# Stick-breaking attention: four steps of score banks, suffix sums two steps behind the scores

## Time and profile before

| | |
|---|---|
| time, median of 3 runs | 1660.34 us (1656.33 to 1660.93) |
| profiled execution | 1661.12 us, its span 1659.4 us |
| TensorE busy | 1567.6 us (94%) |
| VectorE busy | 1299.8 us (78%) |
| ScalarE busy | 714.2 us (43%) |
| stick-breaking stage | 196.9 to 276 us of the span |

### The profile page before, as it was taken

The page is one execution under the profiler, slowest core; times in us unless marked ns, Lnnn a source line. Parts: engine busy times, 40 slices in busy tenths (PEclk is TensorE's granted clock), DMA queues, the critical chain, the costliest instruction groups (busy, mean ns, idle before and its releaser), DMA issues.

```text
span 1659.4 us, 23597 instructions
## 1 busy us (share of the span) xinstructions
PE 1567.6 (94%) x8133; PEld 1384.9 (83%) x8133; DVE 1299.8 (78%) x2634; ACT 714.2 (43%) x1124; POOL 399.6 (24%) x332
## 2 busy tenths in 40 slices
PE   5899877888899999999999999999999999999996
PEld 3687655667899999999999999998888888888885
DVE  6665366737678999999999999837888888888888
ACT  4222374335333343434466776634333333333333
POOL 0000001141413333232312222202333333333330
PEclk9899889898999999999999999999999999999998
DMA  8573300004668878878979899879999999999992
GB/s 315 207 275 143 127 0 1 26 0 175 235 205 273 276 250 275 281 252 261 311 238 316 322 317 315 320 267 321 343 354 359 348 362 346 360 351 355 354 354 95
DMA packets 176963, 426.83 MB, mean 257 GB/s; under 512 B 15168, under 2 KB 99280, under 8 KB 172112
## 3 DMA queue, kind: packets, MB, share of 16 engines
q1 hardware_dynamic: 139984, 291.14, 50.2%
q0 software_dynamic: 36864, 134.23, 23.3%
HBM read 372.88 MB, written 52.43 MB: 256 GB/s over the span
## 4 chain that ended last, share of the span: by engine, by line
PE 71%; DVE 1%; issue 0%; ACT 0%; DVEq 0%; ACTq 0%
PE ps_y L1888 10%; PE ps_y L1892 10%; PE ps_y L1890 10%; PE ps_u L1107 10%; PE ps_u L1105 10%; PE ps_u L1106 10%; PE ps_g L1600 5%; PE ps_q L1287 1%; PE ps_q L1289 1%; PE ps_q L1288 1%; PE ps_s L1299 1%; DVE y_scaled L1863 0%; DVE row L1870 0%; PE ps_u L1912 0%; DVE y_row L1184 0%
## 5 line engine op out<-in xcount | busy, mean ns | idle before, releaser
L1105 PE MATMUL ps_u<-h_hi,u_hi 128*128 128x384 f32 x1024 | 349.4, 341 | 1.7 <-DVE u_lo L1095 1.7
L1107 PE MATMUL ps_u<-h_hi,u_lo 128*128 128x384 f32 x1024 | 345.1, 337 | 0.0
L1106 PE MATMUL ps_u<-h_lo,u_hi 128*128 128x384 f32 x1024 | 345.0, 337 | 0.0
L1767 ACT CAST v_hi<-v_raw 128x1024 fp32r<-128x1024 f32 x128 | 134.7, 1052 | 327.4 <-issue 324.8
L1164 POOL DMA_INDIRECT row<-in_v,row_index x128 | 176.6, 1380 | 401.8 <-DVE y_row L1184 307.0
L1164 POOL DMA_INDIRECT row<-in_u_rows,row_index x128 | 151.9, 1186 | 450.7 <-DVE row_dots L1171 378.6
L1824 DVE TENSOR_TENSOR v_lo<-v_raw,v_hi 128x1024 fp32r<-128x1024 f32 x128 | 160.6, 1255 | 103.3 <-ACT v_hi L1767 103.3
L1888 PE MATMUL ps_y<-v_hi,w_hi 128*128 128x512 f32 x768 | 237.4, 390 | 0.0
L1892 PE MATMUL ps_y<-v_hi,w_lo 128*128 128x512 f32 x768 | 236.5, 389 | 0.0
L1890 PE MATMUL ps_y<-v_lo,w_hi 128*128 128x512 f32 x768 | 236.5, 389 | 0.0
L1095 DVE TENSOR_TENSOR u_lo<-u_raw,u_hi 128x1024 fp32r<-128x1024 f32 x128 | 166.5, 1307 | 80.3 <-ACT u_hi L1088 80.2
(11 more groups left out here) (287 smaller groups left out, 2352.7 us busy)
## 6 DMA issues: line engine op xcount, KB each, us to landing
u_raw<-in_u SPq DMA_DIRECT2D x128, 512.0 KB, 5.0
v_raw<-in_v SPq DMA_DIRECT2D x128, 512.0 KB, 6.0
w_ada<-in_w_ada SPq DMA_DIRECT2D x24, 1024.0 KB, 6.4
activations<-u_act SPq DMA_DIRECT2D x128, 192.0 KB, 5.1
gate_tiles<-g_tile SPq DMA_DIRECT2D x12, 2048.0 KB, 9.1
gates<-gate_tiles SPq DMA_DIRECT2D x32, 768.0 KB, 8.9
act<-activations SPq DMA_DIRECT2D x128, 192.0 KB, 6.4
w_proj<-in_w_proj SPq DMA_DIRECT2D x16, 512.0 KB, 4.0
```

The lines of the kernel that those rows point to most:

```text
L1105: pe.matmul(out, self.hi[n][:, k], hi, start=(k == 0), stop=False)
L1106: pe.matmul(out, self.hi[n][:, k], lo, start=False, stop=False)
L1107: last = pe.matmul(out, self.lo[n][:, k], hi, start=False, stop=(k == KD - 1))
```

```diff
--- before.py
+++ after.py
@@ -601,7 +601,7 @@
         sb = lambda n, s, d=F32: ctx.enter_context(nc.sbuf_tensor(n, s, d))
         pb = lambda n, s: ctx.enter_context(nc.psum_tensor(n, s, F32))
         sem = lambda n: ctx.enter_context(nc.semaphore(n))
-        ND, ZB, RING = SB_HEADS // 2 * TB, 3, 3
+        ND, IN_FLIGHT, RING, LAG = SB_HEADS // 2 * TB, TB, 3, 2
         place = lambda d: (d // TB, TB - 1 - d % TB)
         width = lambda s: T - s * P
         copies = lambda s: 2 if s >= 2 else 1
@@ -609,11 +609,12 @@
         hi = [sb(f"softplus_hi{s}", [P, copies(s), 2, width(s)], F32R) for s in range(TB)]
         lo = [sb(f"softplus_lo{s}", [P, copies(s), 2, width(s)], F32R) for s in range(TB)]
         w = [sb(f"sb_weights{s}", [P, copies(s), 2, width(s)]) for s in range(TB)]
-        ps_z = [pb(f"ps_z{n}", [P, 2, T]) for n in range(ZB)]
+        ps_z = [pb(f"ps_z{s}", [P, 2, T if s < 2 else width(2)]) for s in range(TB)]
+        scores_of = lambda s: ps_z[s][:, :, 0:width(s)]
         ps_o = [pb(f"ps_o{n}", [P, T]) for n in range(2)]
         z_done, mag_done, ez_done, lz_done = sem("z_done"), sem("mag_done"), sem("ez_done"), sem("lz_done")
         soft_done, hi_done, lo_done, suffix_done = sem("soft_done"), sem("soft_hi_done"), sem("soft_lo_done"), sem("suffix_done")
-        w_done, o_done, o_kept = sem("w_done"), sem("o_done"), sem("o_kept")
+        half_done, w_done, o_done, o_kept = sem("half_done"), sem("w_done"), sem("o_done"), sem("o_kept")
         block = ctx.enter_context(nc.Block())
 
         SCALAR_AT = [1, 2, 3, 8, 8, 9, 9, 10]
@@ -630,14 +631,17 @@
         def _(pe):
             def scores(d):
                 p, s = place(d)
-                if d >= ZB:
-                    pe.wait_ge(w_done, d - ZB + 1)
+                if d >= IN_FLIGHT:
+                    pe.wait_ge(w_done, d - IN_FLIGHT + 1)
                 for e in range(2):
                     r = slice(64 * e, 64 * e + 64)
-                    pe.matmul(ps_z[d % ZB][:, e, s * P:T], t16[r, SBK + p, s * P:(s + 1) * P], t16[r, SBQ + p, s * P:T],
-                              start=True, stop=True)
+                    last = pe.matmul(scores_of(s)[:, e], t16[r, SBK + p, s * P:(s + 1) * P], t16[r, SBQ + p, s * P:T],
+                                     start=(e == 0 or s < 2), stop=True, skip_group_check=True)
+                    if e == 0 and s >= 2:
+                        last.then_inc(half_done, 1)
+                        pe.wait_ge(half_done, p * 2 + TB - s)
                 for e in range(2):
-                    last = pe.matmul(ps_z[d % ZB][:, e, s * P:(s + 1) * P], keep["ident_b"][:], keep["future"][:],
+                    last = pe.matmul(scores_of(s)[:, e, 0:P], keep["ident_b"][:], keep["future"][:],
                                      start=False, stop=True, skip_group_check=True)
                 last.then_inc(z_done, 1)
 
@@ -648,7 +652,7 @@
                     for s2 in range(s, TB):
                         sums = keep["neg_tri_r" if s2 == s else "neg_ones_r"][:]
                         for part in (hi, lo):
-                            last = pe.matmul(ps_z[d % ZB][:, e, s2 * P:T], sums, part[s2][:, p % copies(s2), e],
+                            last = pe.matmul(scores_of(s)[:, e, (s2 - s) * P:], sums, part[s2][:, p % copies(s2), e],
                                              start=False, stop=(s2 == TB - 1 and part is lo), skip_group_check=True)
                 last.then_inc(suffix_done, 1)
 
@@ -663,12 +667,12 @@
                                          w[s][:, p % copies(s), e], start=(s == 0), stop=(s == TB - 1))
                 last.then_inc(o_done, 1)
 
-            for d in range(ND + 2):
+            for d in range(ND + LAG + 1):
                 if d < ND:
                     scores(d)
-                if 1 <= d <= ND:
-                    suffix(d - 1)
-                if d > TB and d % TB == 1:
+                if LAG <= d < ND + LAG:
+                    suffix(d - LAG)
+                if d > TB and d % TB == LAG:
                     outputs(d // TB - 1)
 
         @block.scalar
@@ -678,23 +682,23 @@
                 act.wait_ge(suffix_done, d + 1)
                 if p >= copies(s):
                     act.wait_ge(o_done, p - copies(s) + 1)
-                act.activation(w[s][:, p % copies(s)], ps_z[d % ZB][:, :, s * P:T], ACT.Exp).then_inc(w_done, 1)
+                act.activation(w[s][:, p % copies(s)], scores_of(s), ACT.Exp).then_inc(w_done, 1)
 
             act.preload_act_table_set("natural_log_exp_and_others")
-            for d in range(ND + 1):
+            for d in range(ND + LAG):
                 if d < ND:
                     p, s = place(d)
                     x = soft[:, d % RING, :, 0:width(s)]
                     act.wait_ge(z_done, d + 1)
                     if d >= RING:
                         act.wait_ge(lo_done, d - RING + 1)
-                    act.activation(x, ps_z[d % ZB][:, :, s * P:T], ACT.Abs).then_inc(mag_done, 1)
+                    act.activation(x, scores_of(s), ACT.Abs).then_inc(mag_done, 1)
                     act.wait_ge(mag_done, d + 1)
                     act.activation(x, x, ACT.Exp, scale=-1.0).then_inc(ez_done, 1)
                     act.wait_ge(ez_done, d + 1)
                     act.activation(x, x, ACT.Ln, bias=1.0).then_inc(lz_done, 1)
-                if d >= 1:
-                    weights(d - 1)
+                if d >= LAG:
+                    weights(d - LAG)
                 for n in range(operands.SCALAR_STEPS):
                     if SCALAR_AT[n] == d:
                         operands.scalar_step(act, n)
@@ -710,7 +714,7 @@
                 x = soft[:, d % RING, :, 0:width(s)]
                 c = p % copies(s)
                 dve.wait_ge(lz_done, d + 1)
-                dve.scalar_tensor_tensor(x, ps_z[d % ZB][:, :, s * P:T], 0.0, x, ALU.max, ALU.add).then_inc(soft_done, 1)
+                dve.scalar_tensor_tensor(x, scores_of(s), 0.0, x, ALU.max, ALU.add).then_inc(soft_done, 1)
                 dve.wait_ge(soft_done, d + 1)
                 if p >= copies(s):
                     dve.wait_ge(suffix_done, TB * (p - copies(s) + 1))
```

## The result

| | before | after |
|---|---|---|
| time, median of 4 runs | 1660.42 us (1656.33 to 1660.93) | 1651.1 us (1649.87 to 1652.47) |
| span of the profiled execution | 1659.4 us | 1650.7 us |
| first product of the scores starts | 196.85 us | 194.81 us |
| stick-breaking stage, from there to the last product with the values | 79.5 us | 73.1 us |

The ratio of the times is 0.9956, with a 95% interval of 0.9936 to 0.9976. That is 4.0 to 10.6 us off 1660.42 us.

A forecast was written before the change was run, and what follows sets the result against it. A circle of waits between engines, with no engine full, was taken to bound the 79.1 us stage. Of 17.5 us wait, 4, 2 and 1.5 were subtracted, leaving 10 off 1660.3: 1650.3 us; predicted 1650.5, range 1645 to 1657.

The forecast's parts named there:

- a circle of waits: Stick-breaking stage: ScalarE's softplus, VectorE's low part, TensorE's suffix sums and ScalarE's weights wait in turn, 25.8, 17.5 and 19.8 us.
- ready in most steps: With one more step between, TensorE finds the low part and ScalarE the suffix sums ready; some of 17.5 us wait stays.
- The sum behind it: Stage gain: 17.5 - 4 - 2 - 1.5 = 10 us, to about 69 us; later stages only start earlier.
- 4 us at the fill and the end: Part of TensorE's 17.5 us wait that remains at the fill and the last step, where nothing can overlap: 4 us.
- 2 us between wide and narrow steps: Part of TensorE's wait that remains because wide and narrow steps alternate: 2 us.
- The second heads' waits in the shared banks: Eight new waits of TensorE on itself in the shared banks, adding 1.5 us to the stage.
- The strongest way to the other side: TensorE's clock falls from 0.81 to say 0.65, 60.5 us become 75: 1660 to 1663 us; chance of slower 0.07.

## Why the prediction was right, and where its sum was off

**The cause.** The gain comes from the lag of two steps together with a fourth step in flight. With the lag alone put back to one step the stick-breaking stage took 89.35 us instead of 73.1, and with three steps in flight instead of four 97.4 us; before the change it took 79.5 us. With the banks laid out as in the change, neither half of it helps without the other. With three steps in flight, TensorE's scores waited 17.8 us in 13 steps for ScalarE's weights to free a slot, with or without TensorE's wait on itself in the shared banks. Both together cut TensorE's wait for VectorE's low part from 17.5 to 7.8 us. What a lag of two does with the three full slots of the kernel before was not measured.

**The bound.** It was said that no engine fills the stage, that a circle of waits sets it, and that TensorE would then find the low part, and ScalarE the suffix sums, ready in most steps. That holds. TensorE waits for the low part 6 times instead of 11, and ScalarE for the suffix sums 3 times instead of 8, for 10.4 us instead of 19.8. The engines' busy times stayed at 60.8, 52 and 48 us for TensorE, ScalarE and VectorE, and the whole gain of 6.4 us is idle time of TensorE (18.7 to 12.3 us).

**The time.** 1650.5 us was predicted and 1651.1 us measured. The sum behind it was 10 us off the stage, and the stage gave 6.4. In the profiled executions another 2.04 us of the 8.7 lie before the stage, in code that the change does not touch, and nothing was forecast there. Over eight traces, one of each kernel, the stage's first product starts between 194.63 and 195.24 us in the four kernels with a lag of two, and between 196.12 and 197.41 us in the four with a lag of one; what moves it was not found. So the close hit is partly chance. The interval of the measured gain, 4.0 to 10.6 us, holds both 6.4 and 10.

**The terms that were mis-sized.**

- What stays of TensorE's wait for the low part was taken as 4 us at the fill and the end plus 2 us between wide and narrow steps. It is 7.8 us, 2.8 of them ahead of the very last suffix sums. So this wait gave 9.7 us and not 11.5.
- The second heads' waits in the shared banks were taken as 1.5 us. The scores of the narrow steps took 4.9 us more of TensorE's time, since the two heads of such a step had run at the same time in two banks and now follow one another. With the lag of two, the explicit wait lies mostly beside the path: with it taken out, 1.8 of the 4.9 us went, and the stage took 72.6 us, 0.5 us less. What the other 3.1 us cost the stage is not shown. With a lag of one the stage in this layout is 9.9 us longer than before the change, and 7.3 us longer without the explicit wait.
- The suffix sums were taken as unchanged. At the higher granted clock they kept TensorE busy for 29.8 us instead of 33.6, 3.8 us less.
- A wait that was not in the sum: the products with the values wait 3.5 us for the weights instead of 1.1 us. ScalarE now reaches a step of the linear attention 2.7 us before VectorE has made its input, and the weights of the last block stand behind it.

With all scores together 4.7 us longer, 3.8 us less for the suffix sums, 9.7 us less wait for the low part and 2.4 us more wait for the weights leave 6.4 us, apart from smaller terms on both sides.

**The strongest way to the other side** was a lower granted clock once the pauses close. It went the other way: from 0.81 to 0.88. In the trace before, a pause of 2.64 us ahead of the suffix sums of a 384-column step is followed by products at the lower of the two levels (1.2 and 2.4 GHz), with a granted clock of 0.50 from 228.52 to 231.5 us; shown here with starts, lengths and, in brackets, the idle time before:

```profile
228.52 0.69 PE L651 MATMUL ps_z<-softplus_hi,neg_tri_r 128*128 128x384 f32 x1 [2.64 <-DVE softplus_lo L719]
...
230.08 0.63 PE L651 MATMUL ps_z<-softplus_hi,neg_tri_r 128*128 128x384 f32 x1
```

In the trace after, two of the four 384-column steps have no pause there and two a pause of 1.06 and 1.00 us, and the same product takes 0.39 us, at a granted clock of 1.00:

```profile
223.27 0.42 PE L655 MATMUL ps_z<-softplus_hi,neg_tri_r 128*128 128x384 f32 x1
...
224.10 0.39 PE L655 MATMUL ps_z<-softplus_hi,neg_tri_r 128*128 128x384 f32 x1
```

The Trainium skill, "TensorE: Matmul & The Clock Gate", section "What's actually happening", describes the low clock as the default and says that activity releases it; these rows agree, 0.63 us after the pause and 0.39 us without it. But the clock is not what made the stage shorter. With 16 small products put into that pause in the kernel before, the granted clock rose to 0.87 and the stage took 80.1 us, no less than 79.5. A faster TensorE there only waits longer for VectorE, 18.1 us instead of 17.5. What the clock did was to pay back, with 3.8 us off the suffix sums, most of the 4.7 us that were added to the scores.

**What bounds the stage now.** TensorE is idle for 12.3 of 73.1 us. The longest pause is at the end, where TensorE waits 2.80 us for the last low part and then 1.11 us for the last weights. ScalarE's last weights wait 6.3 us for the last suffix sums, as the timeline of ScalarE shows.

```profile
255.72 1.06 ACT L699 ACTIVATE softplus<-softplus 128x1024 f32<-128x1024 f32 x1
256.69 1.44 ACT L685 ACTIVATE sb_weights<-ps_z 128x512 f32<-128x512 f32 x2
264.43 1.02 ACT L685 ACTIVATE sb_weights<-ps_z 128x1024 f32<-128x1024 f32 x1 [6.30 <-PE ps_z L655]
```

No lag helps there, because no further step exists to put between.

## What to carry to other kernels

When engines pass a step around in a circle, count how many steps lie between a product and its reader and how many buffers are in flight, and change both together: here, with the new bank layout, the stage took 17.9 us more than before with the lag but three steps in flight (97.4 against 79.5), 9.9 us more with the slot but a lag of one, and 6.4 us less with both. Of the first two, 7.6 and 2.5 us went away without TensorE's wait on itself in the shared banks. A buffer won by sharing a bank is not free, since what ran side by side in two banks now runs in turn; look whether that lies on the path. And where a gain is a few microseconds of a long program, read the stage in the trace beside the total: outside the stage, the spans of the eight traces differ by up to 9.3 us (1570.6 to 1579.9).

## What the runs showed of the hardware that was not expected

The two heads' scores of a narrow step use the two halves of TensorE's rows. With a bank for each head, the four 256-column products of a step took 0.70 us together; in one bank, one after the other with the wait, 1.45 us; from the same rows without the wait, 1.13 us. The Trainium skill, "TensorEngine Tiling (Array Packing)", section "Gotcha 1: PSUM Pressure", says that different row tiles cannot access one PSUM bank at the same time and that software has to keep them apart. The wait in the change does that, and no run here lets them write together. One after the other, the products of such a step take 0.75 us more, of which 0.32 us go with the wait.

The stretch from the first to the last product of the retrieval's queries differs between the traces by 6.7 us. It is the same in the traces before and after. Before:

```profile
L1287 PE MATMUL ps_q<-h_hi,w_query_hi x112: 389/389/792, 405.5 to 736.7; 128*128 128x512 f32 x112
```

After:

```profile
L1291 PE MATMUL ps_q<-h_hi,w_query_hi x112: 389/389/794, 396.9 to 728.1; 128*128 128x512 f32 x112
```

And in the run of the change that takes the first head's scores for both halves of a shared bank, without TensorE's wait on itself, and that starts this stretch at the same time as the change:

```profile
L1288 PE MATMUL ps_q<-h_hi,w_query_hi x112: 389/389/501, 396.9 to 721.4; 128*128 128x512 f32 x112
```

These are 331.2, 331.2 and 324.5 us. The figures between the slashes are the shortest, median and longest product. One wait of TensorE makes the difference. GpSimd fetches rows of the experts, then computes a low part of the query weights that TensorE needs. After the change, its last fetch command ahead of that takes 3.95 us, and TensorE waits 4.24 us:

```profile
432.65 3.95 POOL L1168 DMA_INDIRECT row<-in_u_rows,row_index  x1 [0.30 <-issue]
```

```profile
439.03 0.79 PE L1291 MATMUL ps_q<-h_hi,w_query_hi 128*128 128x512 f32 x1 [4.24 <-POOL w_query_lo L1277]
```

In the run without TensorE's wait on itself that command takes 0.94 us, and TensorE waits 0.26 us:

```profile
431.64 0.94 POOL L1165 DMA_INDIRECT row<-in_u_rows,row_index  x1 [0.30 <-issue]
```

```profile
435.05 0.50 PE L1288 MATMUL ps_q<-h_hi,w_query_hi 128*128 128x512 f32 x1 [0.26 <-POOL w_query_lo L1274]
```

Behind the long wait TensorE is at the lower clock, with a granted clock of 0.50 from 439.0 to 444.5 us, and its products start 0.43 us apart; in the other run the clock is 1.00 there and they start 0.23 us apart. The wait gives 4.0 us of the 6.7, and some 13 products at 0.2 us each the rest. All eight traces agree: the five with a stretch of 329.3 to 331.2 us have a command of 3.95 or 3.96 us and a wait of 3.4 to 4.3 us, and the three with 324.5 to 325.2 us a command of 0.94 us and a wait of 0.3 to 0.9 us. In the trace of the changed kernel with the lag put back to one step the stretch is short, 324.6 us; so that kernel's span is only 3.2 us above the kernel before, although its stage is 9.9 us longer. Why the command takes 3 us longer in some traces was not found, and with one trace of each kernel it is open whether it goes with the kernel or with the execution.
